# One iteration less between scores and values in a sliding-window attention loop

### What is the reference?

```python
q, k, v = jnp.split(h @ w_in, [qd, qd + kvd], axis=-1)
q = apply_rope(rms_norm_2(q, qk_gain[0]), cos, sin)
k = apply_rope(rms_norm_2(k, qk_gain[1]), cos, sin)
...
s = jnp.einsum('bkgnqd,bknsd->bkgnqs', qb, kb).astype(jnp.float32) * (HEAD_DIM ** -0.5)
s = jnp.where(valid, s, -jnp.inf)
m = jnp.maximum(jnp.max(s, axis=-1, keepdims=True), sink)
e = jnp.exp(s - m)
p = e / (jnp.sum(e, axis=-1, keepdims=True) + jnp.exp(sink - m))
o = jnp.einsum('bkgnqs,bknsd->bkgnqd', p.astype(v.dtype), vb)
return merge_heads(o) @ w_out
```

### What does the change do?

TensorE makes the value product of pair j-2, instead of j-3, and does it at the end of iteration j, behind the transposes of the same pair, instead of between the two halves of a query. It waits for ScalarE's cast of the pair before, instead of VectorE's subtraction. ScalarE copies the transposes ahead of the inverse norm, and casts the product of pair j-2 ahead of the exponentials of pair j-1. VectorE takes the maxima right after the turn, then subtracts for pair j-3, copies the transposes of pair j-2, normalises, and last scales the probabilities of pair j-1, which it had done one iteration later. ScalarE's loop is one iteration shorter, and the output projection has no value product inside for this layer.

```diff
--- before.py
+++ after.py
@@ -1071,7 +1071,7 @@
                         pe.wait_ge(sf["pt_act"], base + j + 1)
                         pe.wait_ge(sf["pt_dve"], base + j + 1)
                         if j > 0:
-                            pe.wait_ge(o_low, PAIRS * i + j)
+                            pe.wait_ge(sf["o_ready"], base + j)
                         for h in range(2):
                             for kt in range(TT):
                                 (a, b), (c, d) = tri(kt)
@@ -1095,8 +1095,6 @@
                                 swa_query(j, 0, KT // 2)
                             if j <= PAIRS:
                                 swa_rotate(j - 1)
-                            if j >= 3:
-                                swa_values(j - 3)
                             if j < PAIRS:
                                 swa_query(j, KT // 2, KT)
                             if j <= PAIRS:
@@ -1107,6 +1105,8 @@
                                 swa_turn(j - 2)
                             if j < PAIRS:
                                 swa_square_sum(j)
+                            if j >= 2:
+                                swa_values(j - 2)
 
                     if KINDS[i] == "swa":
                         swa()
@@ -1119,7 +1119,7 @@
                         steps(pe, 1, PAIRS, sf_pair)
                         sf_pair(PAIRS, 0, last=True)
                     pe.wait_ge(o_low, PAIRS * (i + 1) - 1)
-                    out_proj(i, {"sb": lambda: sb_output(PAIRS - 1), "swa": lambda: swa_values(PAIRS - 1)}.get(KINDS[i]))
+                    out_proj(i, (lambda: sb_output(PAIRS - 1)) if KINDS[i] == "sb" else None)
                     norm(5 + 2 * i)
                     if i + 1 in layers:
                         group_rows(group_of(i + 1, 0), "ffn")
@@ -1492,21 +1492,21 @@
                     swa_inverse(1, pair_of(bank[2]), xn[:, 0:2, :], xn[:, 2:4, :])
                     swa_raw(0)
                     swa_inverse(2, bank[2][:, 0:T], xn[:, 0, :], xn[:, 2, :])
-                    for j in range(1, PAIRS + 3):
+                    for j in range(1, PAIRS + 2):
+                        if j < PAIRS:
+                            swa_raw(j)
                         if j == PAIRS + 1:
                             cast_out(0, 0)
-                        if j >= 3:
-                            act.wait_ge(sf["o_done"], base + j - 2)
-                            copy(mix_hi[:, j - 3, :], bank[3][:, 0:T]).then_inc(sf["o_ready"], 1)
+                        if j >= 2:
+                            act.wait_ge(sf["t_done"], base + j - 1)
+                            copy(probT_l[:, 0, 0:TRI], bank[6][:, 0:TRI]).then_inc(sf["pt_act"], 1)
                         if j == PAIRS + 1:
                             cast_out(0, 1)
                         if j < PAIRS:
-                            swa_raw(j)
-                        if 2 <= j < PAIRS + 2:
-                            act.wait_ge(sf["t_done"], base + j - 1)
-                            copy(probT_l[:, 0, 0:TRI], bank[6][:, 0:TRI]).then_inc(sf["pt_act"], 1)
-                        if j < PAIRS:
                             swa_inverse(j + 2, bank[2][:, 0:T], xn[:, 0, :], xn[:, 2, :])
+                        if j >= 2:
+                            act.wait_ge(sf["o_done"], base + j - 1)
+                            copy(mix_hi[:, j - 2, :], bank[3][:, 0:T]).then_inc(sf["o_ready"], 1)
                         if j <= PAIRS:
                             swa_exp(j - 1)
                     cast_out(0, 2)
@@ -2089,19 +2089,18 @@
                     for j in range(1, PAIRS + 2):
                         if j <= PAIRS:
                             swa_turned(j - 1)
-                        if j >= 2:
-                            swa_scale(j - 2)
+                            swa_maxima(j - 1)
+                        if j >= 3:
+                            low_mix(sf, base + j - 2, j - 3)
                         if j == PAIRS + 1:
                             low_out(0, 0)
-                        if j >= 3:
-                            low_mix(sf, base + j - 2, j - 3)
-                        if j <= PAIRS:
-                            swa_maxima(j - 1)
-                        if j < PAIRS:
-                            swa_normed(j)
                         if j >= 2:
                             dve.wait_ge(sf["t_done"], base + j - 1)
                             V.tensor_copy(probT_l[:, 1, 0:TRI], bank[7][:, 0:TRI]).then_inc(sf["pt_dve"], 1)
+                        if j < PAIRS:
+                            swa_normed(j)
+                        if j <= PAIRS:
+                            swa_scale(j - 1)
                     low_out(0, 1)
                     low_mix(sf, base + PAIRS, PAIRS - 1)
                     low_out(0, 2)
```

### What does the profiler show before the change?

One profiled execution on the slowest core, in us unless ns is written; L12 is line 12 of the kernel. 1 busy time (PEld: TensorE's weight loads), 2 busy tenths in 40 slices (PEclk: granted clock), 3 DMA queues, 4 the chain that ended last, 5 costly groups with the idle time before them and its releaser, 6 DMA issues.

```text
span 2140.5 us, 39494 instructions
## 1 busy us (share of the span) xinstructions
PE 1944.3 (91%) x17154; PEld 1655.9 (77%) x17154; DVE 844.9 (39%) x1454; ACT 722.0 (34%) x1237; POOL 35.4 (2%) x52
## 2 busy tenths in 40 slices
PE   6999977767766999999999999999899999999998
PEld 4788643444443787999977799998689998989998
DVE  1133310110100544545434555453754455555454
ACT  3011200000000454434333444443543444554353
POOL 0100000000000000000000000000000000000000
PEclk9999998998899999999999999999999999999999
DMA  9456899999999846744662575466285467333543
GB/s 402 180 218 273 333 427 427 428 427 428 427 428 427 357 166 276 276 167 192 240 235 89 195 278 197 153 265 260 79 320 192 172 254 302 119 112 131 191 148 128
DMA packets 40432, 552.28 MB, mean 258 GB/s; under 512 B 4481, under 2 KB 4865, under 8 KB 4993
## 3 DMA queue, kind: packets, MB, share of 16 engines
q1 hardware_dynamic: 33696, 454.17, 53.3%
q0 software_dynamic: 6624, 96.47, 11.0%
HBM read 549.58 MB, written 1.05 MB: 257 GB/s over the span
## 4 chain that ended last, share of the span: by engine, by line
PE 72%; DMA 20%; DVE 4%; ACT 2%; issue 1%; SPq 0%; DVEq 0%
PE bank L523 47%; DMA ada_ring<-in_moe_side 13%; PE bank L510 5%; PE bank L582 4%; DMA ring<-in_moe 4%; PE bank L801 2%; PE bank L517 2%; PE bank L559 1%; PE bank L492 1%; DMA ring<-in_v 1%; DMA ada_ring<-in_ada_last 1%; PE bank L594 1%; PE bank L1043 1%; PE bank L567 1%; PE bank L941 1%
## 5 line engine op out<-in xcount | busy, mean ns | idle before, releaser
L523 PE MATMUL bank<-xsq_parts,ring_parts 128*128 128x256 f32 x1664 | 473.6, 285 | 0.0
L523 PEld LDWEIGHTS bank<-xsq_parts,ring_parts 128*128 128x128 f32 x1664 | 322.0, 193 | 0.0
L1187 ACT CAST mixT_parts<-ring 128x1024 fp32r<-128x1024 f32 (+1 forms) x152 | 151.8, 1003 | 186.9 <-PE bank L523 186.8
L523 PE MATMUL bank<-xsq_parts,mixT_parts 128*128 128x256 f32 x704 | 201.8, 287 | 2.8 <-DVE hT_parts L1634 2.8
L523 PE MATMUL bank<-hT_parts,mixT_parts 128*128 128x256 f32 x704 | 200.4, 285 | 0.0
L523 PE MATMUL bank<-xsq_parts,xn_parts 128*128 128x256 f32 x704 | 199.2, 283 | 0.0
L523 PE MATMUL bank<-hT_parts,xn_parts 128*128 128x256 f32 x704 | 199.2, 283 | 0.0
L1840 DVE TENSOR_TENSOR mixT<-mixT,bank 128x128 f32<-128x128 f32 x32 | 9.2, 287 | 339.9 <-ACT mixT L1320 339.9
L523 PEld LDWEIGHTS bank<-xsq_parts,mixT_parts 128*128 128x128 f32 x704 | 136.1, 193 | 4.7 <-issue 4.4
L2133 DVE TENSOR_TENSOR ring_parts<-ring,mixT_parts 128x1024 fp32r<-128x1024 f32 x88 | 107.2, 1225 | 77.1 <-ACT mixT_parts L1187 75.4
L523 PEld LDWEIGHTS bank<-hT_parts,mixT_parts 128*128 128x128 f32 x704 | 136.4, 194 | 0.0
(11 more groups left out here) (354 smaller groups left out, 4056.7 us busy)
## 6 DMA issues: line engine op xcount, KB each, us to landing
ring<-in_moe SPq DMA_DIRECT2D x48, 2048.0 KB, 27.2
ada_ring<-in_moe_side SPq DMA_DIRECT2D x48, 2048.0 KB, 26.0
ada_ring<-in_ada POOLq DMA_DIRECT2D x45, 2048.0 KB, 12.2
ring<-in_gu SPq DMA_DIRECT2D x44, 2048.0 KB, 7.9
ring<-in_down SPq DMA_DIRECT2D x32, 1408.0 KB, 6.1
ring<-in_na SPq DMA_DIRECT2D x12, 2048.0 KB, 9.5
ring<-in_out SPq DMA_DIRECT2D x10, 2048.0 KB, 7.9
ring<-in_qk SPq DMA_DIRECT2D x8, 2048.0 KB, 8.4
```

The source lines that it names most:

```text
L523: m = mm(dst, w[a], x[b], start=start and (a, b) == (0, 0), stop=stop and a == 1)
L1187: return nc.scalar.copy(o, i)
```

### What were the times without the change?

| What | Value |
|---|---|
| median of 3 runs | 2143.07 us |
| the profiled execution | 2142.44 us |
| its span in the profile | 2140.5 us |
| TensorE matmul busy | 1944.3 us (91%) |
| VectorE busy | 844.9 us (39%) |
| ScalarE busy | 722.0 us (34%) |
| mean granted TensorE clock | 0.971 |

### What happened to the run time?

Slower: a run takes 1.0% more time than it did.

The changed kernel takes 2164.19 us, the median of 4 runs (2162.86 to 2165.88), against 2142.76 us of the kernel before in the same measurement: a ratio of 1.0103, 95% interval 1.0092 to 1.0115. It is slower.

The account below looks back on a forecast made before the run. The prediction took a circle through TensorE and VectorE to bound the loop, and the new order to close a longer one through ScalarE too; 14 us for it plus 5.5 for the clock gave 2162.5 us, range 2155 to 2169.

Parts of the forecast that it names:

- The circle of the prediction: Per pair, maxima, exponentials, subtraction, copy, value product, cast, scaling, turning and scores in a row: 9.99 us, 2.3 more than before.
- first term: Maxima and exponentials of a pair, 4.57 us (1521.37 to 1525.94) of the 9.99 us.
- way to a better time: ScalarE and VectorE overlap the two pairs, so TensorE's own work sets the pair: about 2141 us, chance 0.04.
- picture of the kernel before: Loop bound by scores, maxima, next normalised query, rotation, second half of a query, scores: 7.69 us per pair.
- The clock: TensorE's idle time before the value product slows product and queries in most pairs: 0.7 to 1.2 us each, 4 to 7 in all.
- six intervals: Six of the seven intervals between the eight scores hold the longer circle, costing some 14 us.
- two terms: The longer circle in the loop, 14 us, plus TensorE's lowered clock, 5.5 us.
- The tail: The product freed from the output projection moves ahead of it, the wait for the last copies stays: no gain that counts.

### Why the prediction held in its size, and where it fell short

**The main cause.** The change made the kernel slower, 2164.19 us against 2142.76, because in the new order the value product of a pair waits for a VectorE copy that stands behind the next pair's maxima, and two things then wait behind that product on the way to the next scores: the exponentials (behind ScalarE's cast of the product, and through them the scaling and the turn, VectorE's last two operations on the next query) and both halves of the next query's projection (in TensorE's list). A pair of the loop takes 9.87 us at full clock in place of 7.68. The seven intervals of the loop grew from 51.76 to 69.25 us, out of 18.91 us for the whole layer. With the exponentials ahead of the cast and the product back in its old place the pair was 8.13 us and the loop 56.55 us; so these two orders carry 12.70 of the 17.49 us. The other 4.79 us stayed with the rest of the new order: 1.42 in the first interval, which was 6.33 us again with VectorE's order put back, 1.50 in the last, and about half a microsecond in each of four pairs between.

**The circle of the prediction.** The forecast added one circle, a closed chain of waits that each pair has to pass, from rows of before: 9.99 us. The changed kernel's pairs at full clock took 9.86 and 9.87, with these operations one after another in the trace. That is right to 0.13 us, which lie in its first term: it put maxima and exponentials at 4.57 us, up to the start of the scaling, where the changed kernel took 4.44. The engines took their lists in order: ScalarE stood idle 2.21 us ahead of the cast, although the maxima that the exponentials behind it need had been ready for about 1.9 us. The Trainium skill, page "PSUM — Partial Sum Buffer", section "Engine vs sequencer instructions", calls the queues of ScalarE and VectorE strict FIFO and lets matmuls start and complete in program order. The trace agrees with that.

**The step that failed: one circle only.** The forecast let this circle alone set the pair, and its way to a better time was that it would open. Opening it does not help. With the exponentials moved ahead of the cast a pair still took 9.32 us at full clock and 10.80 to 10.95 with a lowered one, and the kernel 2162.17 us. With VectorE's order put back, so that the scaling left the path, the pair was 9.84 us and the kernel 2163.26. What holds it there is a second circle nearly as long, in TensorE's list: maxima, subtraction, copy, product, half of the next query's projection, its rotation, the other half, scores. The forecast's picture of the kernel before had left the product out in the same way: there too it stood on the path, between the rotation and the second half of a query, with 0.28 us of waiting, up to 0.10 us after the copy's end, and 0.88 us of its own. With the first circle opened and TensorE's idle time filled with matmuls that nobody reads, which kept the clock up, the second alone set 9.31 us, and the chain of that pair shows nothing but TensorE and 0.52 us of idle time that ends with the copy. Putting the product back by itself did not help either: 10.86 us per pair, 75.64 us for the loop and 2166.42 us in all, because the first circle then took in the rotation. Only both together brought the pair near its old length, to 8.13 us.

**The clock: right in kind, too large.** The forecast let the idle time of about 2 us per pair lower TensorE's clock in most pairs, for 4 to 7 us. The idle time was 2.25 us, and in every second pair the product ran at 1.55 us in place of 0.88, at a granted clock of 0.50, the lower of its two levels, 1.2 and 2.4 GHz; over such a pair the granted clock was 0.84. In the last interval the product was fast, and the scores ran slow behind 3.92 us of idle time. Against 9.87 us these intervals lost 1.00, 0.87 and 0.71, together 2.6 us, and the 96 small matmuls behind the loop took 1.3 more (7.58 against 6.25 us, at a granted clock of 0.70 against 0.86). These are no after-effect of slowed pairs: with the exponentials and the product both put back, where the pairs kept a granted clock of 1.00 up to the last interval, they took 7.67 us. In the two slowed pairs TensorE's list, not the circle through the exponentials, set the end. Filling the idle time ahead of the products gave every product its 0.88 us and took 1.89 us off the loop; the slow scores of the last interval stayed. The Trainium skill, page "TensorE: Matmul & The Clock Gate", section "HAM oscillation — how this bites in real kernels", tells of a loop whose waits for DMA throttle TensorE afresh in every tile. Here, with 2.25 us of waiting for VectorE, every second pair was slowed.

**What made up for it.** The forecast counted the circle in six intervals, 14 us, and none for the first. These six cost 13.5 us at full clock, the last included, and the first another 1.4, since scaling stands ahead of the turn there too. At full clock the loop thus grew by about 14.9 us, a little more than forecast, and the clock added 3.9 in place of 5.5: the sum of the layer, 18.91 us, lies near the 19.5 of the forecast with two terms off in opposite directions. That the number came out so close is in part luck. The tail gained nothing, as forecast; it lost 1.4 us.

**Open.** The profiled execution was another 2.6 us late ahead of the layer, where no instruction was changed. In the six kernels that put back or filled a part of the change the operation just ahead of the loop started between 1486.49 and 1494.89 us, although none differs ahead of it, so 2.6 us lie within the scatter; no run here tied them to the change.

### What carries over to other kernels?

Before a software pipeline over in-order engines is shortened by a stage, write down every closed chain from one iteration's product to the next one's, not only the longest: the circle through the waits between engines, and the one through each engine's own list. If two are nearly equal (here 9.87 and 9.31 us), undoing one alone gains little (0.55 us of these pairs at full clock) or even costs time, and an experiment on one alone can wrongly acquit it. A value that is needed late should not stand in a list ahead of work that the next iteration needs early, even where its own operations take only 0.88 and 0.37 us.

### What did the runs show of the hardware?

Idle gaps of 2.25 us, one per pair, did not lower the granted clock in every pair. In the changed kernel pairs at 1.00 and at 0.84 alternated, while the gap was the same 2.25 us in both; TensorE was busy 7.13 us in a 9.86 us pair at 1.00 and 8.48 us in a 10.74 us pair at 0.84. With the exponentials ahead of the cast and the same gap, three of four pairs in a row were at 0.84. Filling 1.73 of these 2.25 us, so that 0.52 us of idle time stayed, kept 1.00 in every interval but the last, which still held 3.93 us of idle time and ran the scores behind it at 0.50.
